# The sum over the values in the first attention stage: values as the standing operand, split in two fp32r parts, and the output turned back

## What was changed

The stage `att` calls a new function, `attend_narrow_heads`; the stage `gqa` keeps the old one. GpSimd splits each head's values into a high part (rounded to fp32r) and the rest, and lays the two side by side as 128 columns. ScalarE copies all of the turned probabilities out as the high part and VectorE subtracts it from them for the low part, in two halves of 128x512 each; both parts are fp32r. The sum is made for two row tiles at a time: the 128 value columns stand in the array and the 256 rows' high and low parts pass. Its result, 128 x 256, has the two parts of the values on the partitions and the rows along the columns. ScalarE copies it to SBUF, and one fp32 product for each tile with a constant `fold` (two identities of 64 stacked) adds the two parts and turns the output back. VectorE scales a whole head's output at once. Scores, maximum and exponential are as before, and TensorE waits for the low part of each half before it turns the next unit into it.

```diff
+def attend_narrow_heads(nc, name, ident_dram, heads):
...
+        pT_hi, pT_lo = (st.sb(n, [P, 2, NT, 2 * P], F32R) for n in ("pT_hi", "pT_lo"))
+        v_both = st.sb("v_both", [P, 2, NT, 2 * DV], F32R)
...
+                def turn_p(n):
+                    pe.wait_ge(exped, n + 1)
+                    for h in range(2):
+                        if n:
+                            pe.wait_ge(lo_p, 2 * n - 1 + h)
+                        for c in range(h * HALF, (h + 1) * HALF):
+                            ins = turn(pe, pT_ps[:, c], p[:, n % 2, c * P:(c + 1) * P], ident)
+                        ins.then_inc(turned, 1)
+
+                def weigh_half(m, h):
...
+                    pe.wait_ge(lo_p, 4 * m + 3 + h)
+                    for c in range(h * HALF, (h + 1) * HALF):
+                        for part in (pT_hi, pT_lo):
+                            ins = pe.matmul(oT_ps[:, 0:2 * P], v_both[:, s % 2, c], part[:, m % 2, c],
+                                            start=(c == 0 and part is pT_hi), stop=(c == NT - 1 and part is pT_lo))
+                    if h:
+                        ins.then_inc(weighed, 1)
+
+                def turn_back(m):
+                    j, i = divmod(m, PER)
+                    pe.wait_ge(oT_out, m + 1)
...
+                    if i == 0 and j:
+                        pe.wait_ge(o_out, j)
+                    for u in range(2):
+                        ins = pe.matmul(o_ps[:, 2 * i + u], oT[:, m % 2, u * P:(u + 1) * P], fold[:], start=True, stop=True)
+                    ins.then_inc(backed, 1)
+
+                pe.wait_ge(const_in, 16)
+                for n in range(U + 5):
+                    if n < U:
+                        score(n)
+                    if 2 <= n < U + 2:
+                        turn_p(n - 2)
+                    if 4 <= n < U + 4:
+                        weigh_half((n - 4) // 2, n % 2)
+                    if n >= 6 and n % 2 == 0:
+                        turn_back((n - 6) // 2)
...
+            def _(act):
+                act.preload_act_table(ACT.Exp)
+                for n in range(U + 5):
+                    if n >= 6 and n % 2 == 0:
+                        m = (n - 6) // 2
+                        act.wait_ge(weighed, m + 1)
...
+                        act.activation(oT[:, m % 2], oT_ps[:, 0:2 * P], ACT.Copy).then_inc(oT_out, 1)
+                    if 2 <= n < U + 2:
+                        i = n - 2
+                        m, u = divmod(i, 2)
+                        for h in range(2):
+                            act.wait_ge(turned, 2 * i + h + 1)
...
+                            act.activation(pT_hi[:, m % 2, at, u * P:(u + 1) * P], pT_ps[:, at], ACT.Copy).then_inc(hi_p, 1)
...
+            def _(dve):
...
+                    if 2 <= n < U + 2:
+                        i = n - 2
+                        m, u = divmod(i, 2)
+                        for h in range(2):
+                            dve.wait_ge(hi_p, 2 * i + h + 1)
+                            at = slice(h * HALF, (h + 1) * HALF)
+                            dve.tensor_tensor(pT_lo[:, m % 2, at, u * P:(u + 1) * P], pT_ps[:, at],
+                                              pT_hi[:, m % 2, at, u * P:(u + 1) * P].bitcast(F32), ALU.subtract).then_inc(lo_p, 1)
+                    if n >= NT + 5 and (n - 5) % NT == 0:
+                        j = (n - 5) // NT - 1
...
+                        dve.tensor_tensor(o[:, j % 2], o_ps[:], inverse[:, j % 2].unsqueeze(2).to_broadcast([P, NT, DV]), ALU.mult).then_inc(o_out, 1)
...
+                def split_values(s):
...
+                    pool.tensor_tensor(v_both[:, w, :, 0:DV], vv[:, w], one[:].unsqueeze(2).to_broadcast([P, NT, DV]), ALU.mult).then_inc(hi_v, 1)
+                    pool.wait_ge(hi_v, s + 1)
+                    pool.tensor_tensor(v_both[:, w, :, DV:], vv[:, w], v_both[:, w, :, 0:DV].bitcast(F32), ALU.subtract).then_inc(split_v, 1)
...
+                        pool.tensor_tensor(fold[:], ident[:, 0:DV], ident[:, DV:], ALU.add).then_inc(fold_set, 1)
...
-    attend_heads(nc, "att", ident, dilated + latent)
+    attend_narrow_heads(nc, "att", ident, dilated + latent)
```

More of the change, by code:

```diff
@@ L357, in _, with load_q, load_k, load_table @@
                         split_keys(KV[j])
+def attend_narrow_heads(nc, name, ident_dram, heads):
+    NT = T // P
+    H = len(heads)
+    U = H * NT
+    HALF, PAIRS, PER = NT // 2, U // 2, NT // 2
+    KV = [0]
+    for job in heads[1:]:
+        KV.append(KV[-1] + (job["k"] is not None))
+    SETS = KV[-1] + 1
+    first_of = [KV.index(s) for s in range(SETS)]
+    last_of = [max(j for j in range(H) if KV[j] == s) for s in range(SETS)]
+    biased_jobs = [j for j in range(H) if heads[j]["bias"] is not None]
+    DV = P // 2
+    assert all(job["dv"] == DV for job in heads)
+    stacked = [2 * job["depth"] == P for job in heads]
+    loads_q = [2 if s else 1 for s in stacked]
+    loads_k = [2 if stacked[j] else 1 for j in first_of]
+    q_total = lambda j: 16 * sum(loads_q[i] for i in range(j + 1) if i % 2 == j % 2)
+    k_total = lambda s: 16 * sum(loads_k[i] for i in range(s + 1) if i % 2 == s % 2)
+    bias_count = lambda j: sum(1 for i in biased_jobs if i <= j and i % 2 == j % 2)
+    with Stage(nc, name) as st:
+        ident = st.sb("ident", [P, P])
+        qT, kT = st.sb("qT", [P, 2, T]), st.sb("kT", [P, 2, T])
+        q_hi, q_lo, k_hi, k_lo = (st.sb(n, [P, 2, T], F32R) for n in ("q_hi", "q_lo", "k_hi", "k_lo"))
+        one = st.sb("one", [P, 1])
+        vv = st.sb("v", [P, 2, NT, DV])
+        table = st.sb("table", [P, 2, 2 * T - P]) if biased_jobs else None
+        biased = st.sb("biased", [P, 2, T]) if biased_jobs else None
+        pad = st.sb("pad", [P, 1]) if biased_jobs else None
+        p = st.sb("p", [P, 2, T])
+        pT_hi, pT_lo = (st.sb(n, [P, 2, NT, 2 * P], F32R) for n in ("pT_hi", "pT_lo"))
+        v_both = st.sb("v_both", [P, 2, NT, 2 * DV], F32R)
+        fold = st.sb("fold", [P, DV])
+        oT = st.sb("oT", [P, 2, 2 * P])
+        o = st.sb("o", [P, 2, NT, DV])
+        top, neg_top = st.sb("top", [P, 4]), st.sb("neg_top", [P, 4])
+        total, inverse = st.sb("total", [P, 2, NT]), st.sb("inverse", [P, 2, NT])
+        s_ps = st.ps("s", [P, 2, T])
+        pT_ps = st.ps("pT_ps", [P, NT, P])
+        oT_ps = st.ps("oT_ps", [P, BANK])
+        o_ps = st.ps("o_ps", [P, NT, DV])
+        const_in, one_set, hi_q, hi_k, split_q, split_k = (st.sem(s) for s in ("const_in", "one_set", "hi_q", "hi_k", "split_q", "split_k"))
+        q_in, k_in, v_in, o_stored = (st.sems_of(s, 2) for s in ("q_in", "k_in", "v_in", "o_stored"))
+        table_in = st.sems_of("table_in", 2)
+        scored, topped, exped, turned, hi_p, lo_p, weighed, oT_out, backed, inverted, o_out, dve_steps = (
+            st.sem(s) for s in ("scored", "topped", "exped", "turned", "hi_p", "lo_p", "weighed", "oT_out", "backed", "inverted", "o_out", "dve_steps"))
+        hi_v, split_v, fold_set = (st.sem(s) for s in ("hi_v", "split_v", "fold_set"))
+        with nc.Block() as block:
+            @block.sync
+            def _(sp):
+                def load_q(j):
+                    d = heads[j]["depth"]
+                    if j >= 2:
+                        sp.wait_ge(split_q, j - 1)
+                    sp.dma_start(qT[0:d, j % 2], heads[j]["q"]).then_inc(q_in[j % 2], 16)
+                    if stacked[j]:
+                        sp.dma_start(qT[d:P, j % 2], heads[j]["q"]).then_inc(q_in[j % 2], 16)
+                def load_k(s):
+                    j = first_of[s]
+                    d = heads[j]["depth"]
+                    if s >= 2:
+                        sp.wait_ge(split_k, s - 1)
+                    sp.dma_start(kT[0:d, s % 2], heads[j]["k"]).then_inc(k_in[s % 2], 16)
+                    if stacked[j]:
+                        sp.dma_start(kT[d:P, s % 2], heads[j]["k"]).then_inc(k_in[s % 2], 16)
+                def load_table(j):
+                    if j >= 2:
+                        sp.wait_ge(topped, NT * (j - 1))
+                    sp.dma_start(table[:, j % 2], heads[j]["bias"]).then_inc(table_in[j % 2], 16)
+                def load_v(s):
+                    if s >= 2:
+                        sp.wait_ge(split_v, s - 1)
+                    j = first_of[s]
+                    sp.dma_start(vv[:, s % 2, :, 0:heads[j]["dv"]], heads[j]["v"]).then_inc(v_in[s % 2], 16)
+                def store(j):
+                    sp.wait_ge(o_out, j + 1)
+                    sp.dma_start(heads[j]["out"], o[:, j % 2, :, 0:heads[j]["dv"]]).then_inc(o_stored[j % 2], 16)
+                for j in range(H + 2):
+                    if j < H:
+                        load_q(j)
+                        if first_of[KV[j]] == j:
+                            load_k(KV[j])
+                        if j == 0:
+                            sp.dma_start(ident[:], ident_dram).then_inc(const_in, 16)
+                        if heads[j]["bias"] is not None:
+                            load_table(j)
```

(152 more changed lines are left out.)

## The program it belongs to

```python
def mixer_dilated(q, k, v, rel_bias):
    ...
    w = jax.nn.softmax(jnp.stack(lses, 0), axis=0)
    return jnp.einsum('pbhs,pbhsd->bhsd', w, jnp.stack(outs, 0))

def mixer_mla(c_q, c_kv, k_rope, g_q_latent, w_q_up, g_kv_latent, w_kv_up):
    ...
    def block(args):
        qn, qr = args
        sc = (jnp.einsum('bqhd,bkhd->bhqk', qn, k_nope, preferred_element_type=jnp.float32)
              + jnp.einsum('bqhd,bkd->bhqk', qr, k_r, preferred_element_type=jnp.float32)) * scale
        p = jax.nn.softmax(sc, axis=-1)
        return jnp.einsum('bhqk,bkhd->bqhd', p, v)
```

## Baseline

| | before |
|---|---|
| median of 3 runs | 4546.23 us |
| the profiled execution: its time, span of the profile | 4539.79 us, 4538.0 us |
| TensorE busy in the span, granted clock | 93%, 0.96 of full speed |
| stage `att`, first to last score-to-output work | about 274 to 765 us |
| 280 to 766 us: PE, DVE, ACT, POOL busy | 484.26, 296.60, 227.72, 121.62 us |
| granted clock in that stretch | 1.00 |
| VectorE in a biased unit | add and maximum 1.22, its read 0.08, negation 0.15, copy of half 0.69, inverse 0.15, scaling 0.28 us |
| ScalarE in a biased unit | copy of half 0.60, exponential 1.15, its read 0.19 us |
| ScalarE copy of 128x256 from PSUM elsewhere | 0.38 to 0.40 us |

### One profiled run, no edit

How to read it: one execution, slowest core, us unless ns; L and a number is a source line. 1 busy time by engine, 2 the same in 40 slices (tenths; PEclk the granted TensorE clock), 3 DMA queues, 4 the chain that set the end, 5 groups by cost and what they waited for, 6 DMA issues and landing times. The chain is left out here.

```text
span 4538.0 us, 60421 instructions
## 1 busy us (share of the span) xinstructions
PE 4205.6 (93%) x23815; PEld 3593.6 (79%) x23815; DVE 2013.6 (44%) x3565; ACT 1892.1 (42%) x3045; POOL 1083.4 (24%) x567
## 2 busy tenths in 40 slices
PE   8989998969969999997999998599899999999998
PEld 6879997847747777876999997599788868888886
DVE  4346655257745322313655667655223334000253
ACT  5235444437746654323555554344323243111232
POOL 0033220000013333212232324310642102121342
PEclk9989998969989999998999998799899999999999
DMA  4743112569955232222111111110753214222342
GB/s 127 250 112 88 47 48 72 198 264 420 421 232 173 88 100 95 71 93 93 42 39 38 57 54 39 64 47 23 248 171 116 93 47 135 72 82 65 128 144 105
DMA packets 299819, 545.07 MB, mean 120 GB/s; under 512 B 81763, under 2 KB 172771, under 8 KB 288483
## 3 DMA queue, kind: packets, MB, share of 16 engines
q1 hardware_dynamic: 281916, 476.13, 31.2%
q10 hardware_dynamic: 10416, 38.80, 2.1%
q0 software_dynamic: 7200, 26.22, 1.5%
HBM read 399.06 MB, written 142.02 MB: 119 GB/s over the span
## 5 line engine op out<-in xcount | busy, mean ns | idle before, releaser
L3189 POOL TENSOR_TENSOR end_w_lo<-end_w_raw,end_w_hi 128x1024 fp32r<-128x1024 f32 x144 | 353.7, 2465 | 835.8 <-ACT end_w_hi L3378 835.7
L3621 PE MATMUL end_ps<-end_xT_hi,end_w_hi 128*128 128x512 f32 (+1 forms) x896 | 344.9, 385 | 4.2 <-DVE end_xT_lo L3218 2.4
L3621 PE MATMUL end_ps<-end_xT_lo,end_w_hi 128*128 128x512 f32 (+1 forms) x896 | 342.9, 383 | 0.0
L3621 PE MATMUL end_ps<-end_xT_hi,end_w_lo 128*128 128x512 f32 (+1 forms) x896 | 342.8, 383 | 0.0
L3378 ACT ACTIVATE end_w_hi<-end_w_raw 128x1024 fp32r<-128x1024 f32 x144 | 150.1, 1054 | 268.6 <-PE end_ps L3621 140.1
L2534 POOL TENSOR_TENSOR mid_w_lo<-mid_w_raw,mid_w_hi 128x1024 fp32r<-128x1024 f32 (+1 forms) x64 | 153.4, 2402 | 405.9 <-ACT mid_w_hi L2722 405.9
L254 PE MATMUL att_o_ps<-att_v,att_pT 128*128 128x64 f32 x2048 | 242.7, 272 | 0.0
L254 PEld LDWEIGHTS att_o_ps<-att_v,att_pT 128*128 128x128 f32 x2048 | 238.7, 192 | 0.0
L2892 PE MATMUL mid_ps<-mid_w_hi,mid_xT_hi 128*128 128x512 f32 x576 | 229.2, 398 | 1.7 <-DVE mid_xT_lo L2596 1.7
L2892 PE MATMUL mid_ps<-mid_w_lo,mid_xT_hi 128*128 128x512 f32 x576 | 224.9, 391 | 0.0
L2892 PE MATMUL mid_ps<-mid_w_hi,mid_xT_lo 128*128 128x512 f32 x576 | 224.8, 390 | 0.0
(11 more groups left out here) (554 smaller groups left out, 10496.3 us busy)
## 6 DMA issues: line engine op xcount, KB each, us to landing
moe_wgu<-in_w_gate_up SPq DMA_DIRECT2D x34, 2048.0 KB
moe_wd<-in_w_down SPq DMA_DIRECT2D x34, 1024.0 KB, 14.1
mid_w_raw<-in_w_in SPq DMA_DIRECT2D x60, 512.0 KB, 4.1
end_w_raw<-in_w_ffn_in SPq DMA_DIRECT2D x88, 256.0 KB, 3.2
end_w_raw<-in_w_ffn_out SPq DMA_DIRECT2D x44, 512.0 KB, 3.6
expert_rows<-moe_out ACTq DMA_DIRECT2D x34, 512.0 KB
in_tail<-mid_y SPq DMA_DIRECT2D x56, 256.0 KB, 2.6
qkvT<-mid_conv SPq DMA_DIRECT2D x24, 512.0 KB, 5.5
```

The source lines that it names most:

```text
L3189: pool.tensor_tensor(halves(w_lo, piece), w_raw[:, 2 * q:2 * q + 2], halves(w_hi, piece).bitcast(F32), ALU.subtract).then_inc(w_split, 1)
L3621: ins = pe.matmul(o_, lhsT, rhs, start=(k == 0 and part == 0), stop=(k == KC - 1 and part == 2))
```

## Measured

Run time went down by 1.7%.

The changed kernel takes 4467.40 us (median of 4 runs, 4461.19 to 4477.25) against 4549.44 us of the kernel before (4 runs, 4542.74 to 4555.29; 4546.23 us was the median of the first three): a ratio of 0.9828, 95% interval 0.9812 to 0.9844, or 71 to 86 us less.

What follows compares the result with a forecast made beforehand. The prediction took TensorE to bound the attention stage: 0.97 us saved for two tiles, 62 us over 128 tiles, less about 10 us for stalls, head ends and pipeline filling, leaves 52 us. Forecast 4494 us, range 4478 to 4522 us.

Steps and rivals of the forecast that it cites:

- TensorE bounds the stage, so what its stream loses or gains moves the end: Attention stage: TensorE is busy 484 of the 486 us between 280 and 766 us, so its stream sets the end.
- The old sum at 1.70 us a tile: Sixteen-record sum over the values in the attention stage: removing it takes away 1.70 us a tile, 3.40 us for two.
- The fp32r product at 0.13 us: New sum over the values: sixteen fp32r products of 256 columns, 0.13 us apart, cost about 2.0 us for two tiles.
- The turn back, forecast as 0.43 us: Two fp32 products of 64 columns after the new sum: four records at 0.107 us, 0.43 us for two tiles.
- forecast 2.43 us: TensorE's new sum and turn back together for two tiles, set against 3.40 us for the old sums.
- The deduction of 10 us for stalls, head ends and a longer pipeline: Attention stage: about 10 us off the saving for waits on subtractions, output scaling at head ends and pipeline filling.
- Both stay under 3.1 us, but not by much: VectorE at some 2.85 us and ScalarE at some 2.75 us a tile keep up with TensorE's new 3.10 us period.
- The way to a slower kernel: VectorE waits for the high part's copies, some 3.9 us a tile, 4557 us; chance of slower by over 0.2%: 0.08.

## Review

### Why the prediction was wrong in size and right in direction

**The main cause.** TensorE bounds the stage before and after, and its sum over the values fell from 2 x 1.79 us to 2 x 0.94 us for two row tiles, while the new product that turns the output back added 0.45 us. That is 0.62 us a biased tile and 0.60 us a latent one, 78 us over 128 tiles, of which the profiled stage kept 74.3 (medians: 82 us, interval 71 to 86). Both halves of the idea are needed. With the new order of operands in fp32, eight products of 256 columns in two records each, the kernel took 4571.0 us, slower than before; with fp32r but one row tile to each load, 4578.66 us, slower too. Only 256 columns of a type that takes one record a product, passed to each load, come to 4467.40 us.

**What made the old sum slow** was the loading of weights: 0.111 us a record whether 64 columns passed (1.79 us for sixteen) or 128 (1.78 us in the later attention stage). With weights of 64 columns in place of 128, and the rest of the old sum as it was, the loads came 0.058 us apart. With each of the new fp32r products cut in two of 128 passing columns, sixteen records took 1.79 us, and 1.02 to 1.17 us once their weights had 64 columns in place of 128. The Trainium skill, page "TensorE: Matmul & The Clock Gate", section "LDWEIGHTS (loading the stationary operand)", says that the load goes with the number of weight columns and not with the depth; worked out from its formula, the estimate is 107 ns for 128 columns and 53 for 64. These runs agree, with 0.111 and 0.058 us, and loads of 128 columns that were 64 rows deep came as far apart as others, (0.52 - 0.19) / 3 = 0.11 us. The same page of the Trainium skill, section "Back-to-back issue gap", says that load and product together set the spacing. The trace agrees with that; the 81 ns that it states for 128 passing columns is not what these fp32r records took, 0.112 us, and the measurement decides.

**Step by step.** That TensorE bounds the stage and that the other engines keep up came out as forecast; what made the old sum slow, the forecast did not say. What failed is the size of TensorE's saving, put at 62 us in place of 78, above all the price of the old sum, and the 10 us taken off it.

- "TensorE bounds the stage, so what its stream loses or gains moves the end": right. It was busy 399.39 of 400 us after the change, and making the turn back twice, 256 more records, moved the stage's end by 28.7 us, 0.112 us each.
- The old sum at 1.70 us a tile: mis-sized, it cost 1.79, and this is the first step that failed. The forecast read it from the first product of the sum to the first product of the next scores, and left scores and turns as they were. Read from a group's first weight load to the next group's it is 403.65 to 405.44 us, sixteen records at 0.111; the forecast was short by 0.09 us, twice for two tiles. Between first products the new groups do come to the forecast 2.43 us (two half sums of 1.03, a turn back of 0.37), but then scores and turns lose 0.26 us for two tiles (2 x 1.89 before, 1.71 + 1.81 after), a change that the forecast had at nothing.
- The fp32r product at 0.13 us, for two tiles 16 x 0.13 = 2.08, which the forecast took as 2.0: mis-sized, by the loads it cost 0.118, and two half sums 1.88. The 0.13 was a single gap between two rounded starts in another stage; the next gap there is 0.12 (3206.85 to 3206.97 us). The turn back, forecast as 0.43 us, cost 0.45. Together these terms made the saving 0.49 us a tile in place of 0.62 and 0.60, 62 us in place of 78.
- The deduction of 10 us for stalls, head ends and a longer pipeline: too much, and the trace shows 4. A head's end costs next to nothing (two tiles take 3.37 + 2.59 us there, 5.96 in place of 5.94), and TensorE waits for nothing in the middle of the stage. The tail from the start of the last maximum to that of the last scaling grew from 9.7 to 10.8 us, and while the pipeline filled, the first eight tiles gained 3.7 us in place of 5.0.
- "Both stay under 3.1 us, but not by much": right, with the sizes too high. VectorE was put at 2.85 us a tile by adding durations; with the low part of the probabilities left out of the sum, VectorE was busy 136.41 of 140 us and a biased tile took 2.61 us. ScalarE, put at 2.75 us, was busy 113.80 of 140 us in the changed kernel (300 to 440 us), by estimate 2.4 us a tile. So in the changed kernel VectorE had 0.36 us to spare in 2.97, and no stall came.
- The way to a slower kernel (VectorE doing maximum, copy, subtractions and waits in a row, 4557 us) did not happen: the high part's copies run while VectorE is at the maximum, and both subtractions then go back to back in 1.28 us.

The range ended at 4478 us: the two mis-sized terms (16 us) and the deduction (6 us) make up the 22 us between the forecast saving of 52 and the 74 of the trace. The other 8 us, up to the medians' 82, lie within the runs' spread.

### What to carry to other kernels

Count a TensorE stream in records, and price each at the larger of its load and its passing columns: here 0.11 us for 128 weight columns, 0.118 us for 256 fp32r columns, 0.215 us for an fp32 record of 256. A product with 64 passing columns against 128 weight columns wastes half its time; swap the operands only together with a type that takes one record a product, and with enough columns (here two row tiles) to cover the load. When a group is sized in a trace, mark it from first load to first load, and check the sum of the groups against the period.

### What the runs showed of the hardware that was not expected

- An fp32 sum of 64 columns takes as long as one of 128: 1.79 and 1.78 us for sixteen records.
- A 128x128 load costs nothing once enough columns pass: the scores' fp32r records of 512 columns start 0.23 us apart (402.19, 402.41, 402.65 us before the change), twice the 0.118 us of 256 columns, with no 0.11 us for the load on top.
- Exact fp32 in eight products of 256 columns costs 0.43 us each against 0.118 for fp32r, a factor of 3.7. The Trainium skill, page "FP8 and Floating Point Precision", section "TensorE Precision Notes", says that true fp32 takes four passes. These rows come near that, as two records of 0.216 us, 3.7 times the one fp32r record.
- The time behind the stage isn't quite fixed: 3773 us before and after the change, but 3791 us in the profile with the old sum at half the weights, where the recurrence stage of the second block, 669 us before and after the change, took 682 us (first to last load of its main products, 2069.5 to 2751.9 us). Why was not tried; so the stages' ends are given beside the times.
